# A hybrid encoder block on eight cores: pooling slices of the input projection split in another order and on another engine, squared pooling sums moved to TensorE, and the split order ahead of the feed-forward part

## The chip, the cores and the metric

The kernel runs as one launch on the 8 cores of one Trainium2 chip. The cores do not exchange data: each computes 256 of the 2048 output tokens and, for itself, the keys and values of all of them. The metric is device time in microseconds (us) of the slowest core.

## The reference, cut to what matters

One encoder layer over 16 meta tokens and 2048 tokens of width 1024, in float32:

```python
h = rmsnorm(h_res, norm_mix)
q, k, v, u = split(h @ w_in)                 # 512, 128, 128, 512 columns
q, k = rope(rmsnorm(q)), rope(rmsnorm(k))    # 8 query heads, 2 key heads of 64
attn = rmsnorm(attention(q, k, v), attn_out_norm)
pool = rmsnorm(multiscale_pool(u, w_pool), pool_scale)   # window means 2/4/8/16 minus the token, then 4 maps of 128x128
h_res = h_res + concat(attn, pool) @ w_out
gu = rmsnorm(h_res, norm_ffn) @ w_ffn_in     # 2 x 2816 columns
h_res = h_res + (silu(gate) * up) @ w_ffn_down
out = rmsnorm(h_res, norm_final)             # meta tokens dropped
```

## The kernel before, in words

TensorE (PE) multiplies in a rounded form of float32, so that every operand is split in two: a high part, written by ScalarE (ACT) as a rounded copy, and a low part, the difference, written by VectorE (DVE) or GpSimd (POOL). Each product is then three matmuls, high x high, high x low, low x high (`matmul3`, L71 to L73 in every row). A tile is of use to PE only when its low part is there. All work of an engine runs in the order in which it is written, and semaphores carry the dependences; there is no scheduler, so the order of the calls in the functions `scalar`, `vector`, `gpsimd`, `tensor` (projection) and in the blocks of `encode` (the rest) is the order of the engine.

**Projection (`project`, to about 101 us).** Queries of the own tokens first, then keys and values for 17 token tiles in 9 pairs (`keys_values(i, j)`), for which x arrives by DMA, is rounded on ACT (`split(t)`) and gets its low part on POOL (`split(t)`, L589). For each pair ACT takes squares for the norms, DVE normalises and rotates the keys (`key_post(i)`), PE turns them (`turn_keys(i)`), and ACT and DVE write the high and low part of the turned keys (`key_hi(i)`, `key_lo(i)`, L508). `turn_keys(i)` waits for `key_post(i)` and for `key_lo(i-1)`. DVE builds the rotation tables for all pairs but the first in `gains` (L465), from a table that comes by DMA. POOL scales the queries with their norm in `query_out` (L596) between its x tiles; it waits for `query_reciprocal` on DVE (L527).

At the end come the 8 slices of the pooling input (`pool_input(k)` on PE, 12 matmuls each). Slice k of the weight u has its rounded part from `split_u(k)` on ACT. For the slices in `U_POOL` POOL first multiplies the slice by the norm's gain (`gain_u(k)`, L603), and after ACT's rounding subtracts (L607); for the others ACT takes the gain itself (rows with `ws_raw,g_in`) and DVE subtracts (L448, output `x_lo`). In between PE computes the first scores of head group 0 in 8 chunks (`first_chunk(c)`, L1027), whose maxima DVE takes (`chunk_maximum`, L1344); chunk c may start only when the chunk before it in the same banks has its maximum. When all 8 maxima are there, the negated maximum goes through PE once more (L1033), and attention starts.

**Attention (4 steps of 17 key tiles, to about 205 us).** In step s, PE computes scores of key tile kt, ACT takes the exponential (L1204) and the rounded part of the probabilities, DVE or POOL the low part (L885), and PE, five tiles later, multiplies with the values (L1058 to L1060). In the last step ACT and DVE also round the pooled and mapped channels y (`y_high`, `y_low`), ACT squares them into `sq_y` (`y_square`, at tiles 7 and 10), POOL adds the four squared groups into one (L968, 2 additions), ACT rounds the first output weight at tile `FIRST_AT` (`split_w(0)`) and DVE writes its low part one tile later. After the last values PE sums the added squares over the channels with one matmul by a matrix of ones (`pooling_sums`, L1072).

**Output projection and feed-forward part (from 205 us).** The weights come by DMA as 74 tiles. ACT rounds each (`split_w(w)`), DVE writes the low part (L1391), into a ring of 4 pairs of buffers. Tiles 0 to 3 multiply the pooling half, 4 to 7 the attention half, 8 and 9 are the first "gate" and "up" tile, 10 and 11 the second. After each pair b of attention columns DVE adds the product to the residual (`x2`, L1467), ACT rounds that (`x2_high`), DVE takes its low part (`x2_low`, L1416), and ACT squares the pair (`square_x2`). PE takes the sums of the squares (`x2_sums`, L1126) in the middle of the first "up" tile. Then 22 steps of gate, up and down follow on PE.

The order of ACT around the last place is, before:

```python
for b in range(OUT_PAIRS):
    split_w(2 * OUT_PAIRS + b)
    act.wait_ge(x2_done, b + 1)
    x2_high(2 * b)
    x2_high(2 * b + 1)
    square_x2(b)
```

Of the kernel before, what the change touches and what calls it, by code (L numbers as in the profile page):

```python
# [79 lines left out]
def project(nc, m, a, sem, sb):  # L80
# [86 lines left out]

    U_POOL = (0, 1, 2, 4, 5)

# [109 lines left out]
    def scalar(act, q_high, k_one_copy):  # L279
# [106 lines left out]
        for i in range(3, PAIRS):  # L386
# [11 lines left out]
            if i == PAIRS - 1:  # L398
                split_u(0)
                split_u(1)  # L400
            key_square(i - 1)
            head_norm(i - 1)
# [6 lines left out]
        square(NKT - 1)  # L409
        deviations(PAIRS - 1)  # L410
        key_square(PAIRS - 1)
        key_hi(PAIRS - 3)
        split_u(2)
        split_u(3)
        head_norm(PAIRS - 1)
# [12 lines left out]
    def vector(dve, chunk_maximum, tail_maximum):  # L428
# [122 lines left out]
        query_sums(0)  # L551
        query_sums(1)
        for i in (1, 2):
            dve.wait_ge(rope_in[i], 16)
            gains(rope[:, ANGLES[i]:ANGLES[i + 1]], angles[i], 1)
        for i in range(3, PAIRS):
            key_lo(i - 3)
            if i == 3:
                query_reciprocal(0)
                query_reciprocal(1)  # L560
            if i == TAIL_AT + 1:
                tail_maximum()
            if i == PAIRS - 1:
                chunk_maximum(0)
            norms(i - 1)
            if i == PAIRS - 1:
                chunk_maximum(1)
            key_post(i - 1)
        norms(PAIRS - 1)
        key_lo(PAIRS - 3)  # L570
# [5 lines left out]
        key_lo(PAIRS - 1)  # L576
        chunk_maximum(3)
        chunk_maximum(4)
        split_u(7)
        for c in range(HG + 1, 2 * HG):  # L580
            chunk_maximum(c)

    def gpsimd(pool, ones_row):
# [25 lines left out]
        for t in range(CT, NT):  # L609
# [7 lines left out]
            if CT + 4 <= t < CT + 4 + CT * KV:  # L617
                query_out((t - CT - 4) // KV, t % KV)
        for slices in ((0, 1), (2,), (4, 5)):
            for k in slices:  # L620
# [119 lines left out]
def encode(nc, m, a):  # L740
# [23 lines left out]
    POOL_AT, LAST_POOL_AT = (0, 2, 5, 7, 9, 11, 13, 15), (0, 5, 7, 9, 11)  # L764
    FIRST_AT = 10
    MAP_AT, Y_HI_AT, Y_SQ_AT, Y_SUM_AT = 1, (5, 6, 8, 9), (7, 10), (12, 13)
    STEPS = CT * KV
# [15 lines left out]
    with ExitStack() as ctx:  # L783
# [53 lines left out]
        y_done, y_hi_done, y_lo_done = sem("a_y_done"), sem("a_y_hi_done"), sem("a_y_lo_done")  # L837
        sq_y_done, sq_y_added, y_summed = sem("a_sq_y_done"), sem("a_sq_y_added"), sem("a_y_summed")
        k_copied, ones_set = sem("a_k_copied"), sem("a_ones_set")
# [108 lines left out]
        def _(pool):  # L948
# [6 lines left out]
            for s in range(STEPS):  # L955
                for kt in range(NKT):
                    if on_pool(NKT * s + kt):
                        low(pool.tensor_tensor, pool, s, kt)
                    if (s, kt) in WINDOWS_AT:
                        parts[WINDOWS_AT.index((s, kt))]()  # L960
                    if s == STEPS - 1 and kt in Y_SUM_AT:
                        i = Y_SUM_AT.index(kt)
                        if i == 0:
                            pool.wait_ge(sq_y_done, 2)
                        else:
                            pool.wait_ge(sq_y_added, 1)
                        n = GROUPS >> (i + 1)
                        pool.tensor_tensor(sq_y[:, 0:n], sq_y[:, 0:n], sq_y[:, n:2 * n], ALU.add).then_inc(sq_y_added, 1)  # L968

# [18 lines left out]
        def _(pe):  # L988
# [81 lines left out]
            def pooling_sums():  # L1070
                pe.wait_ge(sq_y_added, 2)
                pe.matmul(ps[:, MIX_SUMS, POOLING * OWN:(POOLING + 1) * OWN], ones[:], sq_y[:, 0, :], start=True,  # L1072
                          stop=True).then_inc(y_summed, 1)

# [119 lines left out]
        def _(act):  # L1194
# [104 lines left out]
            split_w(HI + 2)  # L1299
            split_w(HI + 3)  # L1300
            for b in range(OUT_PAIRS):
                split_w(2 * OUT_PAIRS + b)
                act.wait_ge(x2_done, b + 1)
                x2_high(2 * b)
                x2_high(2 * b + 1)
                square_x2(b)
            act.wait_ge(ss2_done, 1)
# [365 lines left out]
```

## Time and profile before

| | |
|---|---|
| median of 3 runs | 439.24 us (439.12 to 449.35) |
| the profiled execution, device time | 438.92 us |
| its span on the slowest core (core 7) | 437.1 us |
| spans of the 8 cores | 433.2 to 437.1 us |
| busy in the span: PE, DVE, ACT, POOL | 416.2, 294.8, 259.3, 167.1 us |

The span is the time from the first to the last instruction of the slowest core; the rest of the device time, 1.8 us, lies around it. A row of the timeline gives start, duration, engine, line, operation, output <- inputs, the number of merged instructions, and in brackets the idle time of the engine before it with what ended it. The granted clock (PEclk) is the share of full TensorE speed in a stretch.

### The profile page before, as it was taken

The numbers are of one execution on the slowest core, as the hardware profiler recorded it, in microseconds if no ns is written. First come the engines' busy times: TensorE is split into PE (matmuls) and PEld (weight loads), VectorE is DVE, ScalarE is ACT, GpSimd is POOL, SyncE is SP. The second block draws the span as 40 slices with busy tenths as digits, with TensorE's granted clock in tenths as the row PEclk, the third lists the DMA queues.
The fourth block names the chain that finished last, engine by engine and source line by source line (L and its number), as shares of the span: only waits on it lengthen the run. The fifth ranks groups of instructions, "written<-read, shape, count | busy, mean of one in ns | idle before, by whom it ended". The sixth has DMA issues, their size and how long they took to land.

```text
span 437.1 us, 7505 instructions; the slowest of 8 cores (433.2 to 437.1 us)
## 1 busy us (share of the span) xinstructions
PE 416.2 (95%) x2938; PEld 378.9 (87%) x2938; DVE 294.8 (67%) x448; ACT 259.3 (59%) x442; POOL 167.1 (38%) x130
## 2 busy tenths in 40 slices
PE   8998999798999999999998999999999999999994
PEld 7798999776777767666997999999999999999993
DVE  4787667676957797879995665555555555555542
ACT  4686987548877777798554644444444444444440
POOL 0048997734687678237530211211211121121101
PEclk9999999899999999999998999999999999999995
DMA  7999999006800000002443486555655555661002
GB/s 176 315 313 325 341 327 303 8 0 162 251 0 1 0 1 1 0 0 94 148 154 132 136 217 190 187 192 193 191 188 178 178 189 187 193 193 50 1 1 96
DMA packets 20791, 63.53 MB, mean 145 GB/s; under 512 B 2804, under 2 KB 3956, under 8 KB 19860
## 3 DMA queue, kind: packets, MB, share of 16 engines
q1 hardware_dynamic: 20756, 63.05, 45.8%
q8 instruction: 23, 0.38, 0.4%
q14 instruction: 12, 0.10, 0.1%
HBM read 62.00 MB, written 1.05 MB: 144 GB/s over the span
## 4 chain that ended last, share of the span: by engine, by line
PE 67%; DVE 10%; ACT 7%; DMA 6%; issue 4%; POOL 3%; SPq 2%; ACTq 0%; DVEq 0%; POOLq 0%
PE ps L71 17%; PE ps L73 16%; PE ps L72 16%; DMA ws_raw<-in_x_rest 3%; DMA u_sb<-in_rope 3%; PE ps L1004 2%; PE ps L1058 2%; PE ps L1047 2%; PE ps L1048 2%; PE ps L1059 2%; PE ps L1060 2%; DVE rden L1373 2%; DVE p_lo L885 1%; ACT x_tok L313 1%; PE ps L1126 1%
## 5 line engine op out<-in xcount | busy, mean ns | idle before, releaser
L981 POOL TENSOR_TENSOR silu<-silu,rs 128x256 f32<-128x256 f32 x22 | 31.0, 1409 | 162.4 <-ACT silu L1314 162.4
L66 ACT ACTIVATE rounded<-ws_raw 128x1024 fp32r<-128x1024 f32 (+1 forms) x38 | 37.7, 1000 | 27.3 <-PE ps L73 24.6
L1204 ACT ACTIVATE probs<-ps 128x512 f32<-128x512 f32 (+1 forms) x68 | 41.1, 605 | 16.4 <-PE ps L1048 15.5
L885 POOL TENSOR_TENSOR p_lo<-probs,p_hi 128x512 fp32r<-128x512 f32 (+1 forms) x28 | 37.4, 1344 | 34.5 <-ACT p_hi L66 34.0
L589 POOL TENSOR_TENSOR x_lo<-ws_raw,rounded 128x1024 fp32r<-128x1024 f32 x14 | 34.0, 2455 | 27.6 <-ACT rounded L66 27.6
L66 ACT ACTIVATE p_hi<-probs 128x512 fp32r<-128x512 f32 (+1 forms) x68 | 42.7, 633 | 0.0
L885 DVE TENSOR_TENSOR p_lo<-probs,p_hi 128x512 fp32r<-128x512 f32 (+1 forms) x40 | 33.5, 850 | 10.8 <-ACT p_hi L66 10.7
L66 ACT ACTIVATE k_st<-ws_raw 128x1024 fp32r<-128x1024 f32 x19 | 20.1, 1058 | 23.6 <-PE ps L73 23.5
L1339 DVE TENSOR_REDUCE mx<-ps 128x1 f32<-128x1024 f32 x24 | 29.0, 1217 | 7.3 <-PE ps L1004 7.1
L71 PE MATMUL ps<-wkv_hi,rounded 128*128 128x256 f32 x112 | 32.1, 287 | 0.6 <-POOL x_lo L589 0.6
L66 ACT ACTIVATE v_lo<-ws_raw 128x1024 fp32r<-128x1024 f32 x18 | 19.0, 1058 | 22.0 <-PE ps L73 22.0
L66 ACT ACTIVATE v_hi<-ws_raw 128x1024 fp32r<-128x1024 f32 x18 | 19.0, 1058 | 21.6 <-PE ps L73 21.6
L1391 DVE TENSOR_TENSOR k_st<-ws_raw,k_st 128x1024 fp32r<-128x1024 f32 x19 | 23.2, 1223 | 12.7 <-ACT k_st L66 12.7
L72 PE MATMUL ps<-wkv_lo,rounded 128*128 128x256 f32 x112 | 31.5, 281 | 0.0
L73 PE MATMUL ps<-wkv_hi,x_lo 128*128 128x256 f32 x112 | 31.5, 281 | 0.0
L1391 DVE TENSOR_TENSOR v_hi<-ws_raw,v_hi 128x1024 fp32r<-128x1024 f32 x18 | 22.7, 1263 | 12.0 <-ACT v_hi L66 12.0
L1391 DVE TENSOR_TENSOR rounded<-ws_raw,rounded 128x1024 fp32r<-128x1024 f32 x18 | 22.3, 1240 | 12.1 <-ACT rounded L66 12.1
L1391 DVE TENSOR_TENSOR w_over_u<-ws_raw,v_lo 128x1024 fp32r<-128x1024 f32 x17 | 21.9, 1288 | 12.2 <-ACT v_lo L66 12.2
L1058 PE MATMUL ps<-p_hi,v_hi 128*128 128x512 f32 (+1 forms) x68 | 28.4, 418 | 1.7 <-DVE p_lo L885 1.0
L1047 PE MATMUL ps<-q_hi,k_st 128*128 128x512 f32 (+1 forms) x68 | 27.6, 406 | 1.8 <-ACT probs L1204 1.0
L1048 PE MATMUL ps<-q_lo,k_one 65*128 65x512 f32 (+1 forms) x68 | 26.9, 396 | 0.0
L1059 PE MATMUL ps<-p_hi,v_lo 128*64 128x512 f32 (+1 forms) x68 | 26.8, 394 | 0.0
(269 smaller groups left out, 1515.3 us busy)
## 6 DMA issues: line engine op xcount, KB each, us to landing
ws_raw<-in_w_stream SPq DMA_DIRECT2D x74, 512.0 KB, 3.6
x_tok<-in_x_tok SPq DMA_DIRECT2D x16, 512.0 KB, 10.7
ws_raw<-in_x_rest SPq DMA_DIRECT2D x7, 1024.0 KB, 15.7
ws_raw<-in_w_qu SPq DMA_DIRECT2D x16, 256.0 KB, 7.1
x_own<-in_x_own SPq DMA_DIRECT2D x4, 288.0 KB, 7.0
q_raw<-in_w_kv SPq DMA_DIRECT2D x2, 512.0 KB, 11.0
out_x<-y_out SPq DMA_DIRECT2D x3, 256.0 KB, 2.8
u_sb<-in_rope SPq DMA_DIRECT2D x1, 384.0 KB, 11.7
```

Of the source, the lines that this page charges most:

```text
L66: return act.activation(hi, src, ACT.Copy, scale=scale)
L71: pe.matmul(out, st_hi, mv_hi, start=start, stop=False)
L72: pe.matmul(out, st_hi, mv_lo, start=False, stop=False)
L73: return pe.matmul(out, st_lo, mv_hi, start=False, stop=stop)
L589: pool.tensor_tensor(lo, raw_tile(t), hi.bitcast(F32), ALU.subtract).then_inc(x_lo_done, 1)
L885: subtract(p_lo[0:r, n % RING, :], probs[0:r, n % P_RING, :], p_hi[0:r, n % RING, :].bitcast(F32), ALU.subtract).then_inc(pool_lo_done if ...
L1047: pe.matmul(ps[0:r, bank, :], m.k_st[:, g, keys], q_hi[:, g, :], start=True, stop=False)
L1048: pe.matmul(ps[0:r, bank, :], k_one[:, g, keys], q_lo[:, g, :], start=False, stop=True).then_inc(scored, 1)
L1058: pe.matmul(ps[:, VALUES, :], m.v_hi[0:r, g, kt, :], hi, start=kt == 0, stop=False)
L1059: pe.matmul(ps[0:HD, VALUES, :], m.v_lo[0:r, g, kt, :], hi, start=False, stop=False)
L1204: act.activation(probs[0:r, n % P_RING, :], ps[0:r, 4 + (g + kt) % 2, :], ACT.Exp, scale=SCALE).then_inc(exp_done, 1)
L1391: dve.tensor_tensor(w_lo[w % HI], m.w_raw[:, w % RAW, :], w_hi[w % HI].bitcast(F32), ALU.subtract).then_inc(w_lo_done, 1)
```

## The change

Five edits. (1) Ahead of the rotation tables, DVE writes the low part of the first keys and the query reciprocals; before, both stood behind the tables. (2) Slice 2 of the pooling input leaves `U_POOL`: ACT takes its gain, and DVE its low part, between the keys of pair 7 and the norms of pair 8. ACT rounds slice 2 right behind slices 0 and 1, and slice 3 ahead of the key squares of pair 8 (both stood behind `key_hi(6)`). (3) DVE takes the maximum of chunk 5 before the low part of slice 7 and no longer after it. (4) In the last attention step the two additions on POOL go, PE sums the four squared groups itself, and the first output weight is rounded at tile 13 instead of 10. (5) Ahead of the feed-forward part, ACT rounds tile 8 before the loop and tile 9 in its first turn, then the x2 pairs with their squares one turn later, and tiles 10 and 11 last.

```diff
-    U_POOL = (0, 1, 2, 4, 5)
+    U_POOL = (0, 1, 4, 5)
...
                 split_u(0)
                 split_u(1)
+                split_u(2)
             key_square(i - 1)
...
         deviations(PAIRS - 1)
+        split_u(3)
         key_square(PAIRS - 1)
         key_hi(PAIRS - 3)
-        split_u(2)
-        split_u(3)
         head_norm(PAIRS - 1)
...
         query_sums(1)
+        key_lo(0)
+        query_reciprocal(0)
+        query_reciprocal(1)
         for i in (1, 2):
             dve.wait_ge(rope_in[i], 16)
             gains(rope[:, ANGLES[i]:ANGLES[i + 1]], angles[i], 1)
         for i in range(3, PAIRS):
-            key_lo(i - 3)
-            if i == 3:
-                query_reciprocal(0)
-                query_reciprocal(1)
+            if i > 3:
+                key_lo(i - 3)
...
             key_post(i - 1)
+        split_u(2)
         norms(PAIRS - 1)
...
-        chunk_maximum(3)
-        chunk_maximum(4)
+        for c in range(HG - 1, HG + 2):
+            chunk_maximum(c)
         split_u(7)
-        for c in range(HG + 1, 2 * HG):
+        for c in range(HG + 2, 2 * HG):
             chunk_maximum(c)
...
-        for slices in ((0, 1), (2,), (4, 5)):
+        for slices in (U_POOL[0:2], U_POOL[2:4]):
...
-    FIRST_AT = 10
+    FIRST_AT = 13
...
-                        n = GROUPS >> (i + 1)
-                        pool.tensor_tensor(sq_y[:, 0:n], sq_y[:, 0:n], sq_y[:, n:2 * n], ALU.add).then_inc(sq_y_added, 1)
...
             def pooling_sums():
-                pe.wait_ge(sq_y_added, 2)
-                pe.matmul(ps[:, MIX_SUMS, POOLING * OWN:(POOLING + 1) * OWN], ones[:], sq_y[:, 0, :], start=True,
-                          stop=True).then_inc(y_summed, 1)
+                pe.wait_ge(sq_y_done, 2)
+                for k in range(GROUPS):
+                    last = pe.matmul(ps[:, MIX_SUMS, POOLING * OWN:(POOLING + 1) * OWN], ones[:], sq_y[:, k, :],
+                                     start=k == 0, stop=k == GROUPS - 1)
+                last.then_inc(y_summed, 1)
...
+            split_w(2 * OUT_PAIRS)
             for b in range(OUT_PAIRS):
-                split_w(2 * OUT_PAIRS + b)
                 act.wait_ge(x2_done, b + 1)
                 x2_high(2 * b)
                 x2_high(2 * b + 1)
-                square_x2(b)
+                if b == 0:
+                    split_w(2 * OUT_PAIRS + 1)
+                else:
+                    square_x2(b - 1)
+            square_x2(OUT_PAIRS - 1)
+            split_w(2 * OUT_PAIRS + 2)
+            split_w(2 * OUT_PAIRS + 3)
             act.wait_ge(ss2_done, 1)
```

DVE, in the projection behind the sums of the query squares (`ssq`): `k_st` is the low part of the first turned keys, `rsq` the query reciprocals, `rope` the tables.

```order
 L523 TENSOR_REDUCE ssq<-q_sq 128x8 x2
+L508 TENSOR_TENSOR k_st<-ps,k_st 64x2x256
+L527 RECIPROCAL rsq<-sdq 128x8 x2
 L465 TENSOR_TENSOR rope<-u_sb,ps 128x12x64 x2
 L465 TENSOR_TENSOR rope<-rs_b,ps 128x2x64 x2
-L508 TENSOR_TENSOR k_st<-ps,k_st 64x2x256
-L527 RECIPROCAL rsq<-sdq 128x8 x2
```

Three instructions moved ahead of the four that need the table.

ACT, at the end of the projection: `rounded<-ws_raw` is the rounded part of a pooling slice (slices 0 and 1 here), with `g_in` where ACT takes the gain; `v_hi` and `k_sq` are the values' high parts and the key squares of pair 7.

```order
 L318 ACTIVATE sd<-ss,eps 128x2
 L66 ACTIVATE rounded<-ws_raw 128x512 x2
+L66 ACTIVATE rounded<-ws_raw,g_in 128x512
 L330 ACTIVATE v_hi<-ps,rs 128x2x64 x2
 L333 ACTIVATE k_sq<-sd 128x4
```

Slice 2, now with the gain, stands ahead of the work on pair 7. A little later on ACT, around pair 8, before (`k_st` is the high part of the turned keys, `sdh` a norm of the heads, and the two `rounded` rows are slices 2 and 3):

```order
L318 ACTIVATE sd<-ss,eps 128x2
L330 ACTIVATE v_hi<-ps,rs 128x2x64 x2
L333 ACTIVATE k_sq<-sd 128x4
L335 ACTIVATE k_sq<-ps 128x4x64
L66 ACTIVATE k_st<-ps 64x2x256
L66 ACTIVATE rounded<-ws_raw 128x512
L66 ACTIVATE rounded<-ws_raw,g_in 128x512
L340 ACTIVATE sdh<-ssh 128x4
```

The same place after the change:

```order
L318 ACTIVATE sd<-ss,eps 128x2
L66 ACTIVATE rounded<-ws_raw,g_in 128x512
L330 ACTIVATE v_hi<-ps,rs 128x2x64 x2
L333 ACTIVATE k_sq<-sd 128x4
L335 ACTIVATE k_sq<-ps 128x4x64
L66 ACTIVATE k_st<-ps 64x2x256
L340 ACTIVATE sdh<-ssh 128x4
```

Slice 3 moved ahead of the work on pair 8, and no slice stands any more between `k_st` and `sdh`.

ACT, ahead of the feed-forward part, before: `h_hi` is the rounded x2, `sq_x2` its squares, and `rounded`, `k_st`, `v_hi`, `v_lo` with input `ws_raw` are the weight tiles 8, 9, 10 and 11.

```order
L66 ACTIVATE rounded<-ws_raw 128x1024
L66 ACTIVATE h_hi<-x2,g_ffn 128x256 x2
L1273 ACTIVATE sq_x2<-x2 128x512
L66 ACTIVATE k_st<-ws_raw 128x1024
L66 ACTIVATE h_hi<-x2,g_ffn 128x256 x2
L1273 ACTIVATE sq_x2<-x2 128x512
L66 ACTIVATE v_hi<-ws_raw 128x1024
L66 ACTIVATE h_hi<-x2,g_ffn 128x256 x2
L1273 ACTIVATE sq_x2<-x2 128x512
L66 ACTIVATE v_lo<-ws_raw 128x1024
L66 ACTIVATE h_hi<-x2,g_ffn 128x256 x2
L1273 ACTIVATE sq_x2<-x2 128x512
```

The same place after the change:

```order
L66 ACTIVATE rounded<-ws_raw 128x1024
L66 ACTIVATE h_hi<-x2,g_ffn 128x256 x2
L66 ACTIVATE k_st<-ws_raw 128x1024
L66 ACTIVATE h_hi<-x2,g_ffn 128x256 x2
L1269 ACTIVATE sq_x2<-x2 128x512
L66 ACTIVATE h_hi<-x2,g_ffn 128x256 x2
L1269 ACTIVATE sq_x2<-x2 128x512
L66 ACTIVATE h_hi<-x2,g_ffn 128x256 x2
L1269 ACTIVATE sq_x2<-x2 128x512 x2
L66 ACTIVATE v_hi<-ws_raw 128x1024
L66 ACTIVATE v_lo<-ws_raw 128x1024
```

The last `h_hi` pair no longer stands behind a weight tile; tiles 10 and 11 are rounded behind all squares. In the timeline, buffer numbers are left out, so `x2` reads `x` there and `sq_x2` reads `sq_x`.

## Rows read from the trace of the kernel before

**Rows 1.** The page: span and the busy time of each engine.
```profile
span 437.1 us, 7505 instructions; the slowest of 8 cores (433.2 to 437.1 us)
PE 416.2 (95%) x2938; PEld 378.9 (87%) x2938; DVE 294.8 (67%) x448; ACT 259.3 (59%) x442; POOL 167.1 (38%) x130
```
**Rows 2.** Waits, PE's and one of ACT: us in total, times, longest us.
```profile
PE ps L71 <- POOL x_lo L607: 2.6, 1, 2.6
PE ps L683 <- DVE k_st L508: 1.8, 1, 1.8
PE ps L71 <- DVE h_lo L1416: 1.2, 1, 1.2
PE ps L1027 <- DVE mx L1344: 1.1, 1, 1.1
PE ps L1047 <- ACT probs L1204: 1.0, 1, 1.0
PE ps L1058 <- DVE p_lo L885: 1.0, 2, 0.8
...
PE ps L71 <- POOL x_lo L589: 0.6, 1, 0.6
PE ps L71 <- DVE k_st L1391: 0.5, 1, 0.5
...
ACT rounded L66 <- PE ps L73: 24.6, 17, 1.8
```
**Rows 3.** Timeline of DVE and POOL around the rotation tables.
```profile
39.94 1.82 DVE L465 TENSOR_TENSOR rope<-u_sb,ps 128x768 f32<-128x768 f32 x2 [2.67 <-DMA u_sb<-in_rope]
43.31 1.18 POOL L596 TENSOR_TENSOR q_raw<-q_rot,rsq 128x256 f32<-128x256 f32 x2 [1.64 <-DVE rsq L527]
```
**Rows 4.** Timeline of POOL, ACT and DVE at the end of the projection.
```profile
71.77 3.11 POOL L603 TENSOR_SCALAR ws_raw<-ws_raw,g_in 128x512 f32<-128x512 f32 x2 [2.19 <-DMA ws_raw<-in_w_qu]
74.53 1.14 ACT L66 ACTIVATE rounded<-ws_raw 128x512 fp32r<-128x512 f32 x2
79.17 0.42 DVE L502 TENSOR_TENSOR o_sb<-ps,rsh 128x256 f32<-128x256 f32 x1
82.10 1.28 POOL L607 TENSOR_TENSOR x_lo<-ws_raw,rounded 128x512 fp32r<-128x512 f32 x1 [2.73 <-ACT rounded L66]
82.66 1.27 DVE L448 SCALAR_TENSOR_TENSOR x_lo<-ws_raw,g_in,rounded 128x512 fp32r<-128x512 f32 x1 [0.45 <-ACT rounded L66]
90.23 0.74 DVE L448 SCALAR_TENSOR_TENSOR x_lo<-ws_raw,g_in,rounded 128x512 fp32r<-128x512 f32 x1
96.18 3.48 DVE L1344 TENSOR_REDUCE mx<-ps 128x1 f32<-128x1024 f32 x3
```
**Rows 5.** Two stretches: length, busy by engine, granted clock, DMA share, GB/s.
```profile
83.00:87.00 4.00, 3.56 (x18) 3.55 (x19) 3.65 (x10) 0.84 (x2) 4.00 (x4) 0.59 0.02 6
236.00:240.00 4.00, 4.00 (x18) 3.55 (x17) 1.88 (x2) 0.00 (x0) 0.00 (x0) 0.57 0.58 211
```
**Rows 6.** Timeline of ACT, POOL, DVE and PE at the end of attention.
```profile
193.58 1.13 ACT L66 ACTIVATE rounded<-ws_raw 128x1024 fp32r<-128x1024 f32 x1
198.08 3.42 POOL L968 TENSOR_TENSOR sq_y<-sq_y 128x512 f32<-128x512 f32 x2
199.13 4.72 DVE L885 TENSOR_TENSOR p_lo<-probs,p_hi 128x512 fp32r<-128x512 f32 x5
211.76 1.99 PE L1117 MATMUL ps<-sq_mix,ones 128*128 128x256 f32 x8
```
**Rows 7.** Timeline of DVE and ACT ahead of the feed-forward part.
```profile
230.45 0.69 DVE L1467 TENSOR_TENSOR x<-ps,x 128x512 f32<-128x512 f32 x1 [0.33 <-PE ps L73]
232.12 1.04 ACT L66 ACTIVATE v_lo<-ws_raw 128x1024 fp32r<-128x1024 f32 x1
233.06 0.89 ACT L66 ACTIVATE h_hi<-x,g_ffn 128x256 fp32r<-128x256 f32 x2
234.39 1.22 DVE L1391 TENSOR_TENSOR k_st<-ws_raw,k_st 128x1024 fp32r<-128x1024 f32 x1
```

More of the change, by code:

```diff
@@ L764, in encode @@
     POOL_AT, LAST_POOL_AT = (0, 2, 5, 7, 9, 11, 13, 15), (0, 5, 7, 9, 11)
-    FIRST_AT = 10
-    MAP_AT, Y_HI_AT, Y_SQ_AT, Y_SUM_AT = 1, (5, 6, 8, 9), (7, 10), (12, 13)
+    FIRST_AT = 13
+    MAP_AT, Y_HI_AT, Y_SQ_AT = 1, (5, 6, 8, 9), (7, 10)
     STEPS = CT * KV
@@ L837, in encode @@
         y_done, y_hi_done, y_lo_done = sem("a_y_done"), sem("a_y_hi_done"), sem("a_y_lo_done")
-        sq_y_done, sq_y_added, y_summed = sem("a_sq_y_done"), sem("a_sq_y_added"), sem("a_y_summed")
+        sq_y_done, y_summed = sem("a_sq_y_done"), sem("a_y_summed")
         k_copied, ones_set = sem("a_k_copied"), sem("a_ones_set")
@@ L960, in _ @@
                         parts[WINDOWS_AT.index((s, kt))]()
[L961 to L966, printed above, removed]
-                        n = GROUPS >> (i + 1)
-                        pool.tensor_tensor(sq_y[:, 0:n], sq_y[:, 0:n], sq_y[:, n:2 * n], ALU.add).then_inc(sq_y_added, 1)
             for w in POOL_CUTS:
```

## The prediction

> **What bounds the kernel now.** I read four views. First the page: TensorE (PE) is busy in 416.2 of 437.1 us [rows 1], so a change that adds or takes no PE work can only win back PE's idle time, some 21 us, and time in which PE runs at a lowered clock. Second, the waits of PE: the reader is to see that they are few, single and short, and that each has a name [rows 2]. Third, the timeline at each of these waits, to see which engine was late and what stood in front of it in its queue [rows 3, 4, 6, 7]. Fourth, the granted clock behind the two places where PE stood longest: 0.59 of full speed over 83 to 87 us and 0.57 over 236 to 240 us [rows 5]; 0.50 would be the lower of the two levels, 1.2 instead of 2.4 GHz. In these 8 us, 4 x 0.41 + 4 x 0.43 = 3.4 us of full-speed work are lost. Elsewhere the projection's end, attention and the feed-forward part run at full clock or are not touched by the change. The change aims at four places; I price each at the time where it rejoins the unchanged program.
>
> **A, ahead of the rotation tables (edit 1).** Two waits of PE hang here: 1.8 us for the first keys' low part (`k_st`) and 0.6 us for `x_lo` from POOL [rows 2]. DVE had idled 2.67 us for the table's DMA and then computed it, and only then wrote `k_st` and `rsq`; POOL, in order, stood 1.64 us for `rsq` with its next x tile queued behind [rows 3]. After the change both are written in DVE's idle time, so they cost nothing, covered by the same DMA wait; the tables are queued behind them on DVE, and would start late only if the two waited longer than those 2.67 us for ACT. What is late next? POOL's x tiles: its query scaling (1.18 us) now stands between them, so of the 2.4 us I expect PE to get about 1.5 us ahead. But this does not last. POOL starts on the first pooling slice at 71.77 us, after 2.19 us of idling for the weights' DMA [rows 4]; an earlier PE does not bring these earlier. So A is worth 0 at the end of the projection, at most 1.0 us (the part of the stall that slice work would have to follow), at worst 0.
>
> **B, the end of the projection (edits 2 and 3).** Before, PE stood 2.6 us for the low part of slice 2 [rows 2], which POOL made from 82.10 to 83.38 us after idling 2.73 us for ACT, whose rounding of slice 2 stood behind the keys of pair 8 [rows 4]. Now ACT rounds slice 2 right behind slices 0 and 1 (74.53 to 75.67 us, 0.6 each), at about 76.1 us; this pushes the key squares of pair 7, and with them DVE's key work on that pair, which ended at 79.59 us, by 0.5 to about 80.1 us. Then DVE writes the low part of slice 2. Its length was 0.74 us alone and 1.27 us while POOL worked beside it [rows 4]; POOL scales slices 4 and 5 around then, so I take 0.9, between them. PE gets slice 2 at 81.0 us instead of 83.4.
>
> What is queued behind it? On DVE the norms and turned keys of pair 8 and slice 3; on ACT the key squares of pair 8 wait for these norms. So the turned keys that PE needs next come later than before, at about 83.3 us, and PE, which would be done with slice 2 at 82.6 us, stands 0.7 us there and 0.4 us more for slice 3. Slices 4 and 5 follow on POOL one head norm later. From there the order is the old one; the DVE chain of maxima at 1.16 us each (3.48 for three [rows 4]) still ends the stage, and edit 3 removes its slice from in front of the maximum that PE waited 1.1 us for [rows 2]. Counting on from the slices, the last maximum comes 2.1 us earlier: 2.4 at slice 2, 1.6 more because the stretch of 83 to 87 us keeps its clock, minus 1.1 of new waits and 0.8 because DVE's maxima, not PE, close the stage. Bounds: 1.0 if DVE's two splits both take 1.27 us and PE loses half of the clock's part; 3.4 if the new waits are not there and slices 2 and 3 take 0.74.
>
> The Trainium skill (SBUF — State Buffer, "Who interferes with whom") says that a VectorE instruction with two SBUF inputs shares a read path with GpSimd and that the later one blocks for the whole instruction of the other, not for a share. By it the split of slice 2 would wait out a gain multiply; it is a rival below. The trace speaks against the full price: 1.27 us is less than 0.74 plus one whole POOL instruction [rows 4].
>
> **C, the end of attention (edit 4).** Added: three more sums on PE. Eight instructions for four sums took 1.99 us with their drain [rows 6], about 0.4 per sum, so +1.2 us on PE, on the path. Removed: 3.42 us of POOL additions, off the path. But beside them DVE's five last low parts took 4.72 us, 0.94 each [rows 6]; a subtraction of this size took 0.74 us alone [rows 4]. Moved: ACT's 1.13 us of rounding stood in front of the exponentials that PE then waited 1.0 us for [rows 2, 6]; it now stands three tiles later, where ACT runs ahead of PE by less, so I expect about 0.5 us of that wait again. DVE's low part of that weight now falls between the last subtractions, so the waits on `p_lo` (1.0 in all [rows 2]) shrink but do not go. Together the last value product comes about 1.4 us earlier, against 1.2 us of sums: 0.2 us gained. Bounds: all three waits gone, 2.0 - 1.2 = 0.8 gained; nothing gained, 1.2 lost.
>
> **D, ahead of the feed-forward part (edit 5).** Before, the last x2 pair was there at 231.14 us [rows 7], but ACT first squared the pair before and rounded tile 11 (1.04 us from 232.12) and came to it at 233.06. PE stood 1.2 us for its low part and then 0.5 us for the low part of tile 9, `k_st`, which DVE began at 234.39 [rows 2, 7]; behind these stands came the slow 4 us [rows 5]. Now ACT is free when the pair arrives, 1.9 us earlier; DVE's two low parts end at about 232.8, and tile 9 follows at once, 1.22 us, until 234.0 instead of 235.6. PE stands almost nothing for the pair and about 0.9 us for tile 9, so it begins the "up" tile 1.6 us earlier. If it then keeps its clock, another 4 x 0.43 = 1.7 us come back: 3.3 us. Tiles 10 and 11, now last on ACT, get their low parts at about 235.2 and 236.4, and PE needs them some 4 us later; that cover is ample. Bounds: 1.0 (one of the two stands stays, clock falls), 3.6.
>
> **Sum.** 0 + 2.1 + 0.2 + 3.3 = 5.6 us off the profiled execution's 438.92, i.e. 433.3; the median of the runs lies 0.3 above that execution, so 433.6 us. The bounds add up to 438.92 - 8.8 = 430.1 and 438.92 - 0.8 = 438.1; not all ends come together. All eight cores count, and the slowest may be another one (spans 433.2 to 437.1 [rows 1]): a core that lost less clock gains less.
>
> **Rivals.**
> *The clock falls all the same.* The new stands are shorter (1.3, 0.7 and 0.4 us in B, 0.9 in D), but the slowest of eight cores needs only one that falls in each place. For it: today's falls follow stands of 2.6 us and of 1.2 + 0.5 us [rows 2, 5]. Against it: 1.8 us at A and the 1.0 + 1.0 us at C were followed by none. Then B and D lose 1.6 and 1.7 again: 5.6 - 3.3 = 2.3, and 436.9 us.
> *DVE's splits wait out POOL.* The low part of slice 2 takes 0.74 plus one gain multiply of 1.55 us (3.11 for two [rows 4]), 2.3 instead of 0.9, and all of B is 1.4 us later: 435.0 us. For it: POOL multiplies slices 4 and 5 just then. Against it: the 1.27 us. It is the rule of the Trainium skill named above.
> *More comes back than I think.* The waits of B and C vanish nearly whole and A's lead survives in part, all at their upper bounds: 438.9 - 8.8 = 430.1 us, just over 2% faster.
> *Slower: the weight ring enters the feed-forward part late.* One mechanism: tiles 10 and 11 are rounded last, the stream's DMAs for the tiles eight further on wait for them, and the ring runs behind PE for 22 steps. ACT has stood 24.6 us in 17 waits for PE here [rows 2], 1.4 us each: this slack must be eaten first, that is, tile 10 must come over 4 us later than I reckon. From there PE would stand in every step as it now stands once for a weight, 0.5 us [rows 2]: 22 x 0.5 = 11 us, 433.3 + 11 = 444.3 us. The slack of every step speaks against it.
>
> **Chances and range.** Forecast as worked out, 432 to 435 us: 0.55. Clock falls in one or both places: 0.22. DVE waits out POOL: 0.12. More comes back: 0.07. Slower: 0.04. The range of 431.3 to 437.2 us holds the first three and leaves out most of the last two. A change of about 2% (8.8 us) is what a measurement of this kernel can tell from none; below 430.5 us lies nearly all of the case in which more comes back, 0.06; above 448 us only a late ring whose stands are 0.7 us a step or more, 0.02; the other 0.92 lie within, the late ring at 0.5 us a step among them.
>
> **What would show it.** A: no PE wait for `k_st` L508 ahead of 45 us, POOL's slice work still begins at the DMA's landing. B: slice 2 on PE at about 81 us, negated maximum on PE about 2 us earlier than its old time, granted clock above 0.9 over that stretch. C: the sum of four squares on PE takes 1.6 us, and the time from the first value product to the first output product is unchanged within 1 us. D: no weight tile between the squares on ACT, one short PE wait for `k_st`, granted clock near 1 over the 4 us behind it. I am wrong if the slice work begins earlier than the landing explains, if PE waits for DVE's slices as long as it did for POOL's, or if PE waits for weights inside the 22 steps.

## The result, and the profile after

The kernel after takes 433.81 us (median; the runs compared are 433.5 to 434.0 us, of before 439.1 and 439.2): ratio 0.9876, interval [0.9847, 0.9904]. That is 1.2% less, within 2% of before, 0.2 us from the forecast. In one of the profiles below (that of PE's sums alone) cores 0 to 3 ran at a lowered clock from 48 to 208 us; only its cores 4 to 7 are read.

The page after, span and busy times, against [rows 1]: the span is 5.3 us shorter and PE is busy as long as before, so what went shows as PE's idle time (20.9 us before, 14.8 us after).

```profile
span 431.8 us, 7514 instructions; the slowest of 8 cores (429.8 to 431.8 us)
...
PE 417.0 (97%) x2944; PEld 379.2 (88%) x2944; DVE 293.7 (68%) x449; ACT 260.2 (60%) x442; POOL 159.4 (37%) x126
```

PE's waits after (total, times, longest), against [rows 2]. Lines up to L1500 have moved by a few: `x_lo` L607 is now L609, `mx` L1344 is L1346.

```profile
PE ps L1027 <- DVE q_raw L1360: 1.3, 3, 0.8
...
PE ps L71 <- DVE x_lo L448: 1.0, 1, 1.0
...
PE ps L1041 <- DVE q_lo L1364: 0.8, 1, 0.8
PE ps L1052 <- DVE p_lo L887: 0.7, 2, 0.4
PE ps L1021 <- DVE mx L1346: 0.7, 1, 0.7
PE ps L685 <- DVE k_st L508: 0.6, 1, 0.6
PE ps L71 <- DVE k_st L1393: 0.5, 1, 0.5
PE ps L71 <- POOL x_lo L591: 0.5, 1, 0.5
```

Gone are the 2.6 us for slice 2, the 1.8 us ahead of the tables, the 1.2 us for the x2 pair and the 1.0 us for the exponential. What came in their place is short, but there is a new row at the top: PE waits 0.8 us for `q_raw`, the negated maximum at the end of the projection, where it waited 0.35 us.

The timeline after on core 7, at the end of the projection (against [rows 4]):

```profile
71.20 1.56 POOL L605 TENSOR_SCALAR ws_raw<-ws_raw,g_in 128x512 f32<-128x512 f32 x1 [3.10 <-DMA ws_raw<-in_w_qu]
...
74.96 0.71 ACT L66 ACTIVATE rounded<-ws_raw,g_in 128x512 fp32r<-128x512 f32 x1
...
79.51 0.74 DVE L448 SCALAR_TENSOR_TENSOR x_lo<-ws_raw,g_in,rounded 128x512 fp32r<-128x512 f32 x1
...
80.30 0.40 PE L71 MATMUL ps<-xo_hi,rounded 128*128 128x288 f32 x1 [0.96 <-DVE x_lo L448]
...
90.44 2.35 DVE L1346 TENSOR_REDUCE mx<-ps 128x1 f32<-128x1024 f32 x2 [0.83 <-PE ps L1021]
92.98 1.22 DVE L1346 TENSOR_REDUCE mx<-ps 128x1 f32<-128x1024 f32 x1 [0.18 <-PE ps L1021]
94.12 0.74 DVE L448 SCALAR_TENSOR_TENSOR x_lo<-ws_raw,g_in,rounded 128x512 fp32r<-128x512 f32 x1
94.78 2.35 DVE L1346 TENSOR_REDUCE mx<-ps 128x1 f32<-128x1024 f32 x2
...
97.58 0.65 PE L1027 MATMUL ps<-ident,q_raw 128*65 128x128 f32 x4 [0.81 <-DVE q_raw L1360]
...
99.01 0.61 PE L1041 MATMUL ps<-q_hi,k_st 128*128 128x512 f32 x1 [0.78 <-DVE q_lo L1364]
```

The same end of the stage before, DVE and PE on core 7 (beside [rows 4]):

```profile
93.25 2.36 DVE L1344 TENSOR_REDUCE mx<-ps 128x1 f32<-128x1024 f32 x2 [0.82 <-PE ps L1027]
95.52 0.74 DVE L448 SCALAR_TENSOR_TENSOR x_lo<-ws_raw,g_in,rounded 128x512 fp32r<-128x512 f32 x1
...
97.45 0.73 PE L1027 MATMUL ps<-k_st,q_hi 128*128 128x512 f32 x2 [1.06 <-DVE mx L1344]
...
100.11 0.66 PE L1033 MATMUL ps<-ident,q_raw 128*65 128x128 f32 x4 [0.35 <-DVE q_raw L1358]
101.55 0.50 PE L1047 MATMUL ps<-q_hi,k_st 128*128 128x512 f32 x1 [0.78 <-DVE q_lo L1362]
```

Slice 2 is on PE at 80.30 instead of 83.44 us. Edit 3 shows at 94.12: slice 7's low part now stands behind the sixth maximum and not ahead of it. DVE's row of five maxima and this slice lasts 0.28 us longer by that, not less (93.25 to 99.66 us before, 90.44 to 97.13 after). PE waits 0.67 us for the sixth chunk's maximum instead of 1.06, so it has done slice 7 sooner and stands 0.81 us for the negated maximum instead of 0.35. Then 0.65 us of turning, and 0.78 us more for `q_lo`, as before. What follows is in the windows of core 7, after (columns as in [rows 5]):

```profile
83.00:87.00 4.00, 3.75 (x26) 3.04 (x24) 3.80 (x11) 2.34 (x5) 2.42 (x2) 1.00 0.02 6
...
99.00:103.00 4.00, 3.99 (x12) 2.89 (x13) 0.16 (x1) 2.61 (x5) 2.56 (x3) 0.57 0.93 140
236.00:240.00 4.00, 4.00 (x31) 3.85 (x30) 2.06 (x2) 2.59 (x3) 0.00 (x0) 1.00 0.77 221
```

And the window at the start of attention before:

```profile
99.00:103.00 4.00, 2.87 (x18) 2.02 (x17) 1.68 (x4) 3.16 (x6) 3.03 (x2) 1.00 0.57 79
```

Both old falls of the clock are gone (0.59 and 0.57 before), and there is a new one at the start of attention, where the clock was 1.00 before. Cores 4 and 6 have it too (0.58); the other five keep 1.00 there.

To see which part of the gain is whose, I cut the run at five instructions, read on all 8 cores. The cut at POOL's first gain multiplication takes out the landing of the slices' DMA, which varies from core to core (70.3 to 71.8 us before, 70.5 to 71.6 us after).

| stretch, us | before | after |
|---|---|---|
| POOL's first gain multiplication to negated maximum on PE | 28.25 to 29.65, mean 28.91 | 26.34 to 26.46 |
| first score to the sums of squared attention (`sq_mix`) | 110.15 to 110.23 | 110.00 to 110.05; 111.00 to 111.21 on three |
| from there to the last x2 pair | 18.68 to 18.75 | 18.61 |
| last x2 pair to the norm of x2 on ACT | 10.28 to 10.38; 11.97 to 12.05 on three | 8.60 to 8.64 |
| from there to the end | 193.5 to 195.2 | 193.9 to 194.6 |

The first stretch of before hangs in part on the landing too: among the cores whose clock did not fall it is 28.6 to 28.8 us where the slices landed earliest (69.2 to 70.6 us, in this run and in those below) and 27.7 to 28.0 us where they landed after 72.5 us.

On core 7, the slowest in both: 71.77 - 71.20 = 0.57 (landing), 28.34 - 26.38 = 1.96, 110.21 - 111.14 = -0.93, 0.08, 12.00 - 8.63 = 3.37 and 194.67 - 194.41 = 0.26 (end) make the 5.31 us by which its span shrank.

The two other places after, on core 7, against [rows 6, 7]:

```profile
194.40 1.29 POOL L887 TENSOR_TENSOR p_lo<-probs,p_hi 128x512 fp32r<-128x512 f32 x1 [1.22 <-ACT p_hi L66]
194.84 1.40 DVE L887 TENSOR_TENSOR p_lo<-probs,p_hi 128x512 fp32r<-128x512 f32 x1
196.95 2.07 DVE L887 TENSOR_TENSOR p_lo<-probs,p_hi 128x512 fp32r<-128x512 f32 x3
...
228.76 0.69 DVE L1469 TENSOR_TENSOR x<-ps,x 128x512 f32<-128x512 f32 x1 [0.50 <-PE ps L73]
...
229.49 0.91 ACT L66 ACTIVATE h_hi<-x,g_ffn 128x256 fp32r<-128x256 f32 x2 [0.56 <-DVE x L1469]
...
230.95 1.22 DVE L1393 TENSOR_TENSOR k_st<-ws_raw,k_st 128x1024 fp32r<-128x1024 f32 x1
```

Three of DVE's last low parts take 0.69 each without POOL's additions (0.94 before); the one ahead of them takes 1.40, beside a low part on POOL. ACT rounds the last pair 0.73 us after DVE began it, where 2.6 us lay between, and tile 9 follows on DVE 2.2 us after that beginning instead of 3.9.

### The profile page after: what moved, and what is told of

Its sections match the earlier page's. It is cut to its first block, busy times and chain, and to the rows that moved or that the text cites. A ratio compares the mean times of both kernels' runs of the same rounds, so it can differ in the third digit from the quotient of the medians.

```text
span 431.8 us, 7514 instructions; the slowest of 8 cores (429.8 to 431.8 us)
## 1 busy us (share of the span) xinstructions
PE 417.0 (97%) x2944; PEld 379.2 (88%) x2944; DVE 293.7 (68%) x449; ACT 260.2 (60%) x442; POOL 159.4 (37%) x126
## 4 chain that ended last, share of the span: by engine, by line
PE 66%; POOL 11%; DMA 6%; ACT 5%; issue 4%; DVE 4%; SPq 3%; ACTq 0%; POOLq 0%; DVEq 0%
PE ps L71 17%; PE ps L73 16%; PE ps L72 16%; POOL x_lo L591 4%; DMA ws_raw<-in_x_rest 4%; PE ps L1041 2%; PE ps L1052 2%; PE ps L1042 2%; PE ps L998 2%; DMA ws_raw<-in_w_qu 2%; PE ps L1053 2%; PE ps L1054 2%; POOL p_lo L887 2%; ACT p_hi L66 1%; ACT probs L1200 1%
## 5 line engine op out<-in xcount | busy, mean ns | idle before, releaser
L66 ACT ACTIVATE rounded<-ws_raw 128x1024 fp32r<-128x1024 f32 (+1 forms) x37 | 37.2, 1011 | 27.8 <-PE ps L73 25.9
L591 POOL TENSOR_TENSOR x_lo<-ws_raw,rounded 128x1024 fp32r<-128x1024 f32 x14 | 34.0, 2444 | 27.7 <-ACT rounded L66 27.7
## 6 DMA issues: line engine op xcount, KB each, us to landing
ws_raw<-in_x_rest SPq DMA_DIRECT2D x7, 1024.0 KB, 14.8
```

The source lines that it names most:

```text
L66: return act.activation(hi, src, ACT.Copy, scale=scale)
L591: pool.tensor_tensor(lo, raw_tile(t), hi.bitcast(F32), ALU.subtract).then_inc(x_lo_done, 1)
```

## The experiments

Times are medians or ratios with intervals; "a core" is the mean span over all cores of the runs that the comparison uses. Stretches are those of the table.

### Each edit alone

The four kernels are before with, each, only the lines of the diff of A (edit 1), B (2 and 3), C (4) and D (5). A, on DVE:

```diff
         query_sums(1)
+        key_lo(0)
+        query_reciprocal(0)
+        query_reciprocal(1)
         for i in (1, 2):
```

> The kernel before with edit 1 alone (first keys' low part and query reciprocals ahead of the rotation tables). Theory: PE's 1.8 us wait for the first keys goes, but the slices of u land and POOL scales them at the same time as before, so the time to the start of attention is unchanged within 0.4 us and the kernel takes 438.8 to 439.3 us. Rival, the lead survives: the negated maximum goes through PE 1 us or more earlier and the kernel takes 438.2 us or less.

> The kernel before with edits 2 and 3 alone (slice 2 on DVE, order of the slices, one maximum ahead of slice 7). Theory: the gain of this place needs none of the other edits: negated maximum 2.5 us earlier than before (core 7, 100.1 to 97.6 us), no lowered clock over 81 to 87 us, and on some cores a new fall of the clock behind the stands at the start of attention that takes back about 1.1 us there; kernel 437 to 438 us. Rival, the gain came from the earlier keys of edit 1: negated maximum less than 1.5 us earlier, kernel 438 us or more.

> The kernel before with edit 4 alone (PE sums the squares, first output weight at tile 13). Theory: the 1.2 us of sums on PE and the shorter waits balance; from the first score to the last x2 pair 0.1 to 0.5 us shorter; kernel 438.7 to 439.2 us. Rival, the sums cost more than the waits give: that stretch is longer, kernel 439.5 us or more.

> The kernel before with edit 5 alone (order of ACT ahead of the feed-forward part). Theory: last x2 pair to the sums of the squares shrinks from 6.6 to 7.9 us to 4.9 to 5.0 us on every core, the clock over the 5 us behind it is 1.00 on all cores where before it fell on three; the slowest core gains 1.6 (stand) + 1.7 (clock): kernel about 436 us. Rival, the clock falls all the same on some core: 437.3 to 437.8 us.

| | ratio | a core, us | what the stretches show |
|---|---|---|---|
| A | 0.9989 [0.9971, 1.0006] | -0.2 | first gain to maximum 27.80 to 29.67 |
| B | 0.9920 [0.9895, 0.9945] | -2.15 | same, 26.33 to 27.22; three cores 111.2 to 111.4 in attention |
| C | 0.9974 [0.9956, 0.9991] | -0.3 | 110.03 + 18.61 against 110.19 + 18.70: -0.25 |
| D | 0.9922 [0.9892, 0.9952] | -2.3 | x2 to norm 8.60 to 8.64 on all eight |

A alone: PE's stand of 1.8 us goes and its next tile runs 1.6 us earlier on core 7 (0.9 us on the mean of the cores), but POOL stands for the slices as before, 2.32 us instead of 2.19 (2.5 and 2.2 on the mean). These are rows of core 7:

```profile
45.33 0.38 PE L71 MATMUL ps<-wkv_hi,rounded 128*128 128x256 f32 x1 [0.45 <-POOL x_lo L590]
...
70.91 3.11 POOL L604 TENSOR_SCALAR ws_raw<-ws_raw,g_in 128x512 f32<-128x512 f32 x2 [2.32 <-DMA ws_raw<-in_w_qu]
```

Yet A is not quite without use: with B alone four cores take 27.05 to 27.22 us where A and B together take 26.46 at most in the kernel after. On those four POOL stood 1.0 to 1.2 us for ACT's rounding, which was late behind the squares of x and the turned keys that ACT had waited for; with A the keys run ahead and only the landing counts. So A's lead is worth up to 0.8 us on some cores, once B has taken the stand behind it. D went as expected, with the clock. The parts together make -4.95 us a core. The whole made -4.85 in the two profiled executions of the first measurement and -3.9 in the second, on another chip than the parts; why the second is smaller is open.

### Is it the stands that lower the clock?

Two kernels keep PE at work in a stand with multiplications whose result nobody reads, and shorten no wait: in before, ahead of slice 2, the last x2 pair and the first "up" tile; in after, ahead of the negated maximum and of the first score.

```diff
+            if k == 2:
+                for _ in range(18):
+                    pe.matmul(ps[:, 0, 0:XO], u_place(m.rounded, 0)[:, 0:P], xo_hi[:, 0, :], start=True, stop=True)
             pool_input(k)
```
```diff
+            idle_work(3)
             turn_max(0, 0)
+            idle_work(3)
```

> The kernel before, with extra multiplications that nobody reads in two of PE's stands: 18 of 128x288 ahead of slice 2 (2.4 us), and 9 + 4 of 128x256 ahead of the last x2 pair and of the first up tile (1.1 and 0.5 us). No wait is shortened. Theory, the stands lower the clock: with PE kept at work the clock stays at 1.00 over 81 to 87 us and 236 to 240 us on all cores, every core's negated maximum goes through PE near 99.0 us (as on cores 2 and 5 before, where it did not fall) where others had 100 to 101, and the kernel takes 435.7 to 437.0 us. Rival, the clock falls there whatever PE does (by what the other engines do, or by its own course): falls remain on three or more cores in each place and the kernel takes 439 us or more.

> The kernel after, with 3 + 3 extra multiplications of 128x512 that nobody reads (0.64 us each time) in the two stands of PE between slice 7, the negated maximum and the first score. Theory, these stands of 0.81 and 0.78 us make the clock fall that costs cores 4, 6 and 7 about 1.15 us at the start of attention: with them filled, the first score to the thirteenth value product takes 14.65 us on all eight cores (after: 15.8 us on three), and the kernel takes 0.6 to 1.1 us less than the kernel after. Rival, the fall comes from the way the work starts there (ACT's table load and short first tiles): some cores still take 15.8 us, same time as the kernel after.

> The kernel after unchanged, beside the others on one chip. Theory: 433.3 to 434.3 us; again one to four cores with 15.8 us from the first score to the thirteenth value product, on no core a fall over 81 to 87 or 236 to 240 us. The four edits alone gave ratios of 0.9989, 0.992, 0.9974 and 0.9922, 8.5 us together; rival to the first comparison's 5.4 us: if the parts add up whole, the ratio here is 0.981 (431 us).

Before, filled: the clock stays at 1.00 in both places on all eight cores; unfilled, 32 of 44 cores fell in the first place and 13 of 44 in the second, so that eight without a fall say less there. Timeline (PE) of core 0, which had a clock of 0.50 over 83 to 87 us in before, and its windows:

```profile
80.75 2.56 PE L721 MATMUL ps<-xo_hi,rounded 128*128 128x288 f32 x18
...
84.16 0.40 PE L71 MATMUL ps<-xo_hi,rounded 128*128 128x288 f32 x1 [0.85 <-POOL x_lo L607]
```
```profile
83.00:87.00 4.00, 3.15 (x25) 2.89 (x24) 3.54 (x9) 1.33 (x4) 4.00 (x3) 1.00 0.02 4
...
236.00:240.00 4.00, 4.00 (x25) 3.69 (x26) 2.06 (x2) 0.00 (x0) 0.00 (x0) 1.00 0.68 220
```

The mechanism stands in the first place, but not its price: ratio 0.9975 [0.9956, 0.9993], 1.0 us a core, where the theory said 2.2 to 3.5. The gain is small because in the projection a kept clock does not reach the end of the stage. Over 52 cores of kernels without B, the first stretch took 28.0 us (mean of 20 cores without a fall), 28.7 (24 with one) and 29.7 (8 with two): a fall takes 1.7 us of PE's work there (measured as lost share of the clock times its length), but moves the negated maximum by 0.7 only (0.8 among the cores whose slices landed after 72.3 us: 27.8 without a fall, 28.6 with one), since DVE's maxima close the stage. Ahead of the feed-forward part nothing hides it: 10.3 us without a fall (39 cores), 11.9 with one (13 cores).

After, filled: 110.0 to 110.1 us from the first score to the sums on all eight cores; core 7's window:

```profile
99.00:103.00 4.00, 3.69 (x18) 2.16 (x17) 1.36 (x4) 3.47 (x7) 3.80 (x2) 1.00 0.50 149
```

The unchanged kernel beside it had 111.1 to 111.2 on four cores of eight, 110.0 on the others, so the two stands make the fall, and it costs 1.1 us on a core that has it. (Its two fast times, 436.0 and 436.5 us, missed the 433.3 to 434.3 expected: on this chip before took 439.5 to 441.0. The ratio, 0.9906, speaks against the rival's 0.981.) It doesn't show in the time of the slowest core, 0.9902 [0.9867, 0.9938] filled and 0.9906 [0.9874, 0.9939] unchanged; on the mean of the cores the filled kernel takes 0.5 us less (432.7 against 433.15), about what four cores of eight would make.

### The two halves of C

```diff
-    FIRST_AT = 10
+    FIRST_AT = 13
```

The other kernel has the sums on PE and `FIRST_AT = 10`.

> The kernel before with one half of edit 4: the first output weight is rounded at tile 13 instead of 10; POOL's two additions stay. In the kernel before, from the first score to the sum of the pooled squares on PE took 103.7 us and from there to the attention sums 6.5 us; after the change 102.4 and 7.6. Theory, the waits shrink by where the weight stands on ACT and DVE: 102.4 to 102.9 us and still 6.5 us, so that this half alone gains 0.8 to 1.3 us, more than the whole edit. Rival, POOL's additions hold DVE's low parts back: 103.2 us or more, gain under 0.5 us.

> The kernel before with the other half of edit 4: PE sums the four squared groups, POOL's additions go; the first output weight stays at tile 10. Theory, the position of the weight makes the waits: 103.4 to 103.8 us from the first score to the pooled sums as before, 7.6 us from there to the attention sums, so 0.8 to 1.2 us slower than before. Rival, it was POOL's additions: 102.4 to 102.9 us and 7.6 us, no loss.

From the first score to the last x2 pair (rows of 8 cores, of 4 in the second): before 128.89, weight at tile 13 alone 128.50, sums on PE alone 128.41, both 128.64. To the pooled sums it takes 103.7 before, 103.1 with the moved weight, 102.2 with PE's sums, 102.4 with both. So the rival is nearer on both, though 103.1 lies just under its 103.2 and 102.2 under its 102.4: POOL's additions held DVE back. (The time of one execution, 442.2 us for the moved weight, decides nothing; the stretches do.) With PE's sums alone the waits for `p_lo` of 0.78 + 0.18 us are gone, with the weight still at tile 10 and its 1.0 us wait still there (core 7):

```profile
195.19 0.50 PE L1039 MATMUL ps<-q_hi,k_st 128*128 128x512 f32 x1 [1.02 <-ACT probs L1198]
...
199.09 3.08 DVE L885 TENSOR_TENSOR p_lo<-probs,p_hi 128x512 fp32r<-128x512 f32 x5
```

With the weight moved alone, that wait turns into two for `p_lo`:

```profile
199.20 0.50 PE L1058 MATMUL ps<-p_hi,v_hi 128*128 128x512 f32 x1 [0.41 <-DVE p_lo L885]
...
204.39 0.50 PE L1058 MATMUL ps<-p_hi,v_hi 128*128 128x512 f32 x1 [0.68 <-DVE p_lo L885]
```

The moved weight alone still gains 0.4 us over before; on top of PE's sums the move loses 0.2 us.

### The new stands of B

If the stands that B brought are a matter of order, they can go. Three variants of after; the first:

```diff
             if i == PAIRS - 1:
                 chunk_maximum(1)
+            if i == PAIRS - 1:
+                split_u(2)
             key_post(i - 1)
-        split_u(2)
-        norms(PAIRS - 1)
         key_lo(PAIRS - 3)
+        norms(PAIRS - 1)
...
         key_lo(PAIRS - 1)
-        for c in range(HG - 1, HG + 2):
-            chunk_maximum(c)
         split_u(7)
-        for c in range(HG + 2, 2 * HG):
+        for c in range(HG - 1, 2 * HG):
             chunk_maximum(c)
```

On ACT `key_hi(6)` moves ahead of the last squares of x.

> The kernel after, with three moves in the same place. DVE writes slice 2's low part ahead of the keys of pair 7 (it idles 2.2 us there) and slice 7's low part ahead of the third maximum (it idles 0.8 us there); ACT rounds the turned keys of pair 6 ahead of the last squares of x, and DVE takes their low part ahead of the norms of pair 8. Theory, the new stands of the change (0.96 us for slice 2, 0.61 us for the turned keys, 0.67 and 0.81 us at the end) were in the order and not in the amount of work: the negated maximum goes through PE 1.5 to 2.2 us earlier than in the kernel after (95.3 to 95.9 us against 97.4), and the kernel takes 431.5 to 432.3 us. Rival, DVE's and ACT's chain through the keys of pair 8 ends the stage anyway: only slice 7's 0.7 us comes, 433 us.

> The kernel after, the end of the projection ordered by what the trace of the last variant showed (its slice 2 on DVE took 1.7 to 1.8 us beside POOL's two-input subtraction, not 0.74): DVE takes slice 2 behind the keys of pair 7, then the turned keys of pair 6, then slice 3, and slice 7 ahead of the third maximum; ACT rounds the turned keys of pair 6 and slice 3 ahead of the last squares of x, and slice 4 ahead of the head norm of pair 8. Theory: from POOL's first gain multiplication to the negated maximum on PE 24.2 to 24.6 us (before 28.25 to 29.65, after 26.34 to 26.46, the last variant 24.82 to 24.93), slice 2 takes 0.74 to 0.87 us on DVE, no fall of the clock ahead of the feed-forward part on any core, kernel about 2.5 us less than the kernel after. Rival, DVE's maxima at 1.18 us each close the stage whatever comes before: 24.8 us again.

> The variant with the early slices 2 and 7 (24.84 us from POOL's first gain multiplication to the negated maximum), with two more moves: ACT rounds slice 4 ahead of the head norm of pair 8, where it idles 0.56 us for DVE, and the first output weight goes back to tile 10, PE's sums staying. Theory: PE's 0.44 us for POOL's low part of slice 4 goes and the stage takes 24.4 to 24.6 us; from the first score to the last x2 pair 128.4 us as with PE's sums alone (after: 128.64); no fall of the clock ahead of the feed-forward part on any core; in all 2.2 to 2.5 us a core less than the kernel after. Rival, the end of the stage hangs on DVE's maxima and not on slice 4: 24.84 us, and only the 0.2 us of the weight comes.

The first takes 24.82 to 24.93 us for the stretch (after: 26.4), so 1.5 us less, the low end of its theory. It has no fall at the start of attention, and gives 0.9854 [0.9822, 0.9886], 6.4 us a core less than before and 2.5 less than the unchanged kernel beside it. But DVE's slice 2 was not free:

```profile
76.24 2.58 POOL L608 TENSOR_TENSOR x_lo<-ws_raw,rounded 128x512 fp32r<-128x512 f32 x2
...
77.56 1.82 DVE L448 SCALAR_TENSOR_TENSOR x_lo<-ws_raw,g_in,rounded 128x512 fp32r<-128x512 f32 x1 [0.59 <-ACT rounded L66]
```

It began 1.26 us ahead of the end of POOL's subtractions (core 0) and ended 0.56 us behind it. The second variant takes it away from there (0.74 to 1.00 us) and is slower, 25.4 to 25.7 us, 0.9863 [0.9829, 0.9896]; neither theory gave that. Its ACT row suggests why: DVE's norms of pair 8 now came behind both slices, ACT stood 1.12 us for them, and the keys of pair 8 were late.

```profile
82.93 0.63 ACT L330 ACTIVATE v_hi<-ps,rs 128x128 fp32r<-128x128 f32 x2 [1.12 <-DVE rs L459]
```

The third is the first with slice 4 earlier on ACT and the weight back at tile 10. The slice gave nothing (24.80 to 24.85): the wait for it went and one of 0.35 us for the last turned keys came, and DVE's five maxima and the slice in front of them follow one another without a gap over 0.2 us, and they close the stage. The weight gave its 0.2 us (128.40). It has the lowest ratio, 0.9838 [0.9805, 0.9870], 6.6 us a core less than before, against 3.9 for the kernel after; the time doesn't tell it from the first variant, only the 0.2 us in attention do.

```profile
93.51 3.49 DVE L1345 TENSOR_REDUCE mx<-ps 128x1 f32<-128x1024 f32 x3 [0.18 <-PE ps L1020]
```

## Why the prediction came out as it did

**A, forecast 0.** Right on its reason: PE 1.6 us ahead on core 7 (1.5 was expected; 0.9 on the mean of the cores), and the landing of the slices unmoved. What it lacked is that the lead is worth up to 0.8 us on some cores with B in place; that lies within the bound of 1.0.

**B, forecast 2.1 us, measured 1.96** on core 7 without the landing, 2.5 on the mean of the cores. The steps: slice 2 at 81.0 us was 80.87 counted from the landing of before; its stand 0.96 instead of 1.3; the turned keys 0.61 instead of 0.7; slice 3 none instead of 0.4; DVE's low part 0.74 instead of 0.9. The clock, put at 1.6 less 0.8 for the end of the stage, shows 0.7 there (the rival on the clock took off the whole 1.6, twice what the sum had counted). Two sizes cancelled: the stands were put too long, and the end of the stage was put at no cost of its own. With slice 2 2.6 us earlier, 0.7 of clock and 0.6 of the one stand, B would have given an estimated 2.7 us; 0.28 of the missing 0.7 went in DVE's row of maxima, and the rest wasn't followed.

**The step that failed** is "from there the order is the old one", with the maximum that edit 3 was to take out of PE's wait. It was given no price at the start of attention, and cost 1.1 us there on core 7 (111.14 against 110.03 on the cores that did not fall), so that B's 1.96 left 0.9. I had read the maximum that PE no longer waits for off the table of waits, and did not follow DVE's queue to its end: edit 3 takes 0.4 us from that wait and gives it to the next, where the stand of 0.81 us lies close to one of 0.78. In the rival on the clock I looked only at the two old places. The fall came at a third, on 10 of 24 cores of the three executions with B's order, for 1.1 us each; on such a core it takes back over half of B. That the two stands make it is shown by filling them; that edit 3 brought them together is read from the rows and wasn't run by itself. The three variants, which take slice 7 out from between the maxima, have 0.32 to 0.36 us in place of the 0.81, and none of their 24 cores fell; but they move other work too.

**C, forecast 0.2, measured 0.26** on the cores that did not fall. The terms are near: the pooled sums come 1.26 us earlier (1.4 was expected) and take 1.1 us more (1.2). The reason is half wrong: PE's sums alone, without POOL's additions, gave 0.5, and the move of the weight, which gains 0.4 by itself, cost 0.2 beside them.

**D, forecast 3.3, measured 3.37:** 1.7 us of stands on every core (10.3 to 8.6), and 1.6 of clock on those that fell. Tile 9 made PE wait 0.5 us instead of 0.9.

**The sum** on core 7, with C's 0.26, is 1.96 + 0.26 + 3.37 = 5.6 us, as forecast. That the time came out 0.2 us off is partly luck: the unforeseen 1.1 us at the start of attention was made good by 0.57 us of an earlier landing and 0.26 us at the end, in which the program is the same. The prediction held that only about 2% can be told from none here; the interval [0.9847, 0.9904] leaves out 1, so that a change of 1.2% was told from none. That step failed too: the runs compared lay within 0.5 us of each other on either side, against the 8.8 us that the prediction wanted for a change to be seen.

**The rivals:** the clock fell in neither old place on any core with the edit for it (56 and 56 cores in all). DVE's slices did not wait out POOL's gain multiplication: 0.74 to 0.87 us over the eight cores beside it. But the argument against that rival was misread: the 1.27 us began 0.72 us ahead of the end of POOL's subtraction, so that waiting it out would have made 1.46 and not 0.74 plus a whole instruction; it was nearly waited out, as the last section shows. (The 0.74 at 90.23 us, read as alone, stood beside POOL's write of `k_one`; the one at 95.52 was alone, 0.74 too.) More did not come back with this change, only with the other edits of the variants. PE waits for no weight in the 22 steps.

## What to carry to other kernels

Price a stand of PE at the point where its stage is closed: here 1.7 us of lowered clock cost the full 1.6 us where PE itself is last, and 0.7 us where another engine's chain ends later. When a piece of work is moved out of one wait, follow the queue to the end of the stage; a wait that is shortened ahead of a chain which lasts as long as before comes back at the chain's end, here close enough to another to lower the clock. With eight cores, compare stretches between instructions core by core, counted from the landing that starts them: most repeat within 0.1 us where the kernel's time varies by 1 us.

## What the runs showed of the hardware that I had not expected

A fall of the clock takes a nearly fixed amount, 1.7 us of full-speed work, or twice that (3.4) on some cores (8 of the 52 above). The cores do not agree on it: in the kernel after, the last three stands of the projection are 0.65 to 0.67, 0.80 to 0.82 and 0.78 us on all eight cores, and 4, 6 and 7 fell, the other five didn't. What decides that is open. The stand ahead of the tables, 1.83 us on core 7 of before, varies from core to core; the longest in the kernels without A, 2.45 us with C alone, was followed by a fall at 44 us, and one of 2.08 us was not.

Beside POOL's two-input subtraction a two-input low part on DVE took 1.69 to 1.82 us instead of 0.74, nearly the rest of POOL's instruction and its own. The traces show a simple rule here: a DVE low part with two inputs in SBUF (slices and `p_lo`) that began under a POOL subtraction or addition of two tensors, over 0.25 us ahead of its end, ended 0.54 to 0.56 us behind that end, whenever it had begun; that holds for all of them in the fourteen traces, over 1,400. Beside POOL's casts of one tensor it was the same (0.54 to 0.55 us). The 1.27 us of [rows 4] and the 1.40 us of `p_lo` at 194.84 are such cases, and so are the 96 low parts that began under the two additions on POOL in the kernels that keep these: this is how the additions held DVE back. Beside POOL's multiplication, which reads one tensor and a column of gains, a slice took 0.74 us when it began at most 1.04 us ahead of its end, and 0.75 to 1.00 us when it began 1.08 to 1.33 us ahead. DVE's low part of the turned keys, which reads one input from PSUM, took 0.68 us beside the same subtractions. The Trainium skill (SBUF — State Buffer, "Who interferes with whom") has a DVE instruction with two SBUF inputs contend with any GpSimd instruction that reads SBUF, and none with one outside the two-port modes; the runs agree on the subtraction and on the turned keys, and only in part on the multiplication.
